# Five regroupings in a 12-sublayer chain: shared opening, a stacked rank product, reordered bounds, a slab's low part on GpSimd, a quartered last store

### What does this kernel compute?

```python
def first_block(x, ...):                 # 2 layers: HGRN mixer, then sparse attention
    h = x
    for layer in range(2):
        h = h + mixer(rms_norm(h, attn_norm[layer]))
        h = h + conv_ffn(rms_norm(h, ffn_norm[layer]))
    return rms_norm(h, final_norm)       # followed at once by the next block's first norm

def second_block(x, ...):                # 2 layers: hybrid mixer, then gated linear attention
    h = x
    for l in range(2):
        g = norm_g[l]
        h = h + 0.5 * rms_norm_2(swiglu(rms_norm_2(h, g[0]), ...), g[1])
        hn = rms_norm_2(h, g[2])
        m = even_mixer(hn) if l == 0 else odd_mixer(hn)   # stick-breaking heads || conv; GLA
        h = h + rms_norm_2(m, g[3])
        h = h + 0.5 * rms_norm_2(swiglu(rms_norm_2(h, g[4]), ...), g[5])
    return h

def odd_mixer(h, w_in, w_gate, b_gate, ...):
    q, k, v, r, g_lr = split(h @ w_in)                    # g_lr: 16 columns, the "rank"
    g = log_sigmoid(g_lr @ w_gate + b_gate) / 16.0
    ...
```

### What does the change do?

Five things. (1) In the beginning, ScalarE squares one half of each token block and VectorE the other; each of the two makes four of the eight scaled chunks; VectorE also rounds the last pair; the first slab arrives in two halves, and the products on it run half by half, into two banks. (2) The 16 rank columns of the gated linear attention: the high part and the low part are put side by side as 32 columns, multiplied by both halves of the split activations in one product of 512 columns, and added up behind it. Only these columns are split. (3) In the hybrid mixer the last two bounds of the stick-breaking heads go ahead of the attended low part, and the first part of the output projection runs the high products of both chunks before the low ones. (4) At the border with two norms the next slab's low part is made by GpSimd instead of VectorE. (5) The last 512 columns of the output are updated and stored in two quarters.

```diff
 # (1) ScalarE and VectorE, beginning
+            def whole_first(k):
+                act.wait_ge(turned, NK // 2 + k // 2 + 1)
+                act.activation(by_block(first_x[:, k, :]), turned_chunk(k), ACT.Copy, scale=col("attn_norm", k)).then_inc(x_whole_act, 1)
...
-            for g in PAIRS:
+            for k in (2, 3, 6, 7):
+                whole_first(k)
+            for g in PAIRS[:3]:
                 split_first(g)
...
+            def square_first(tb):
+                at = slice(0, 512)
+                dve.wait_ge(x_in[tb], 16)
+                dve.tensor_tensor_reduce(words(512 * tb, 512), h[:, tb, at], h[:, tb, at], 1.0 / D, EPS, ALU.mult, ALU.add,
+                                         ssq_eps[:, tb:tb + 1]).then_inc(rms_eps, 1)
...
-            for k in range(NK):
+            for k in (0, 1, 4, 5):
                 whole_first(k)
-            for g in PAIRS:
+            for g in PAIRS[:3]:
                 split_first(g)
+            high_first(PAIRS[3])
+            split_first(PAIRS[3])
 # TensorE, beginning
-            keep_warm(6)
+            keep_warm(3)
...
-            for b in range(2):
-                for k in range(NK):
-                    pe.wait_ge(x_whole, k + 1)
+            for part, rows_in_ in enumerate((top_rows_in, raw_full[0])):
+                pe.wait_ge(rows_in_, 16)
+                for b in range(2):
+                    for k in range(part * HALF_K, part * HALF_K + HALF_K):
...
 # (2) rank columns
-                    features(2, 2, 0, GATE_RANK, 0).then_inc(slab_used[2], 1)
+                    for k in range(NK):
+                        ins = pe.matmul(ps[0:2 * GATE_RANK, 2, :], w_hi[2][:, k * SLAB:k * SLAB + 2 * GATE_RANK],
+                                        x_pair[:, k, :, :].rearrange("p x t -> p (x t)"), start=k == 0, stop=k == NK - 1)
+                    ins.then_inc(slab_used[2], 1)
...
-                    dve.tensor_copy(la["rank"], ps[0:GATE_RANK, 2, 0:SEQ]).then_inc(gate_rank, 1)
+                    dve.tensor_reduce(la["rank"], ps[0:2 * GATE_RANK, 2, :].rearrange("p (x t) -> p t x", x=2), AX_X, ALU.add)\
+                        .then_inc(gate_rank, 1)
 # (3) hybrid
-                    attended_low(0)
                     stick_bound(6)
                     stick_bound(7)
+                    attended_low(0)
...
 # (4) border with two norms: VectorE, then GpSimd
-            joint_block(0, lambda: low_part(FFN_SLOTS[1][3], 0))
+            joint_block(0)
+            lows.skip(FFN_SLOTS[1][3], 1)
...
-            split_normed(0, "norm_g_2", 0, {2: first_gained, 4: lambda: low_part(FFN_SLOTS[1][3], 1), 6: lambda: gained_half(1, 1)})
+            split_normed(0, "norm_g_2", 0, {2: first_gained, 6: lambda: gained_half(1, 1)})
...
-            ffn_elsewhere(2)
+            pool.wait_ge(h_gained, 2)
+            low_one(FFN_SLOTS[2][1])
 # (5) end
-                    for tb in range(NTB):
-                        gain_block(tb, FFN_SLOTS[5][1], 4.0 * EPS)
-                        add_normed_block(tb)
+                    gain_block(0, FFN_SLOTS[5][1], 4.0 * EPS)
+                    add_normed_block(0)
+                    gain_block(1, FFN_SLOTS[5][1], 4.0 * EPS)
+                    add_normed_half(1, 0)
+                    for at, done in ((slice(512, 768), last_quarter), (slice(768, 1024), h_ready)):
+                        dve.scalar_tensor_tensor(h[:, 1, at], xn[:, 1, at], rstd[:, 1:2], h[:, 1, at], ALU.mult, ALU.add).then_inc(done, 1)
```

More of the change, by code:

```diff
@@ L305, in build @@
             sem("cv_tap"), sem("cv_turn"), sem("cv_ms"), sem("cv_std"), sem("cv_norm"), sem("cv_back"), sem("cv_silu"))
-        stored, x_whole = sem("stored"), sem("x_whole")
+        stored, x_whole, x_whole_act, top_rows_in = sem("stored"), sem("x_whole"), sem("x_whole_act"), sem("top_rows_in")
+        last_quarter = sem("last_quarter")
         block = ctx.enter_context(nc.Block())
@@ L318, in raw_cols, with rank_cols @@
             return raw[s][:, :].rearrange("p (c n) -> p c n", c=NK)[:, :, a:a + n]
+        def rank_cols(t, a):
+            return t[2][:, :].rearrange("p (c n) -> p c n", c=NK)[:, :, a:a + GATE_RANK]
         def raw_rows(s):
@@ L360, in gla_views @@
                 qt=words(10752, 1024), scores=words(12800, 1024), cross=words(13824, 512),
-                sq=[words(6656, 1024), words(7680, 1024)], near=words(9728, 512), rank=proj[0:GATE_RANK, 12, 0:SEQ])
+                sq=[words(6656, 1024), words(7680, 1024)], near=words(9728, 512), rank=proj[0:2 * GATE_RANK, 12, 0:SEQ])
         def dsa_views():
@@ L518, in _ @@
                 sp.dma_start(h[:, tb, :], A["x"][0, tb * P:tb * P + P, :]).then_inc(x_in[tb], 16)
-            for s in range(RING):
+            first_slab = col_slab(hgrn_in, D)
+            ring.take(0)
+            sp.wait_ge(slab_ready[0], 1)
+            sp.dma_start(raw_cols(0)[:, 0:HALF_K, :], first_slab[:, 0:HALF_K, :]).then_inc(top_rows_in, 16)
+            sp.dma_start(raw_cols(0)[:, HALF_K:NK, :], first_slab[:, HALF_K:NK, :]).then_inc(raw_full[0], 16)
+            for s in range(1, RING):
                 load(s, [(raw_cols(s), col_slab(hgrn_in, D + s * SLAB))])
@@ L562, in _ @@
                     at = slice(half * 512, half * 512 + 512)
+                    if tb == 1 and half == 1:
+                        at = slice(768, 1024)
+                        sp.wait_ge(last_quarter, 1)
+                        sp.dma_start(out[0, P:2 * P, 512:768], h[:, 1, 512:768]).then_inc(stored, 16)
                     sp.wait_ge(done, 2 * 11 - 1 + tb)
                     sp.dma_start(out[0, tb * P:tb * P + P, at], h[:, tb, at]).then_inc(stored, 16)
-            sp.wait_ge(stored, 16 * 2 * NTB)
+            sp.wait_ge(stored, 16 * (2 * NTB + 1))
         @block.gpsimd
@@ L619, in _ @@
             ffn_elsewhere(1)
-            ffn_elsewhere(2)
+            pool.wait_ge(h_gained, 2)
+            low_one(FFN_SLOTS[2][1])
+            a, b, c, d = FFN_SLOTS[2]
+            ring.skip(a, NF)
+            ring.skip(b, 1)
+            ring.skip(c, NF - 1)
+            ring.skip(d, NF - 1)
             for s in range(RING):
@@ L737, in square_first @@
                 act.wait_ge(x_in[tb], 16)
-                for part in range(2):
-                    square_half(tb, part, h[:, tb, part * 512:part * 512 + 512], D ** -0.5)
+                act.activation(squares[:, 512:1024], h[:, tb, 512:1024], ACT.Square, scale=D ** -0.5,
+                               accum_out=ssq[:, 2 * tb + 1:2 * tb + 2]).then_inc(rms_sq, 2)
                 root_of_sum(tb)
@@ L768, in split_normed @@
                 split_block(tb, EACH, [col(name, i * NK + c) for c in range(NK)], 4, at)
+            def whole_first(k):
+                act.wait_ge(turned, NK // 2 + k // 2 + 1)
+                act.activation(by_block(first_x[:, k, :]), turned_chunk(k), ACT.Copy, scale=col("attn_norm", k)).then_inc(x_whole_act, 1)
             def split_first(g):
-                act.wait_ge(x_whole, g.stop)
+                pair = g.start // 2
+                if pair % 2:
+                    act.wait_ge(x_whole_act, pair + 1)
+                else:
+                    act.wait_ge(x_whole, pair + 2)
                 act.activation(x_hi[:, g, :], first_x[:, g, :], ACT.Copy).then_inc(x_hi_done, 1)
@@ L971, in _ @@
                 act.wait_ge(slab_used[s], ring.uses[s])
-                at, bank = slice(s * 512, s * 512 + 512), 4 + s if s else FIRST_BANK
-                act.activation(la["k"][:, at], ps[:, bank, :], ACT.Sigmoid, scale=-1.0)
-                act.activation(la["f"][:, at], ps[:, bank, :], ACT.Sigmoid).then_inc(proj_free[s], 1)
+                at = slice(s * 512, s * 512 + 512)
+                src = ps[:, 4 + s, :].rearrange("p (b t) -> p b t", t=SEQ) if s else ps[:, FIRST_BANK:FIRST_BANK + 2, 0:SEQ]
+                act.activation(la["k"][:, at].rearrange("p (b t) -> p b t", t=SEQ), src, ACT.Sigmoid, scale=-1.0)
+                act.activation(la["f"][:, at].rearrange("p (b t) -> p b t", t=SEQ), src, ACT.Sigmoid).then_inc(proj_free[s], 1)
             columns(n_first, n_rows, 2)
@@ L1134, in _ @@
                 if l == 1:
-                    high_one(2)
+                    u, full = ring.take(2)
+                    act.wait_ge(raw_full[2], full)
+                    act.wait_ge(slab_used[2], u + 1)
+                    act.activation(rank_cols(w_hi, 0), rank_cols(raw, 0), ACT.Copy).then_inc(hi_done[2], 1)
                 high_one(3, 2 - l)
@@ L1224, in _ @@
                     la = gla_views()
-                    act.dma_start(w_gate[0:GATE_RANK, :], A["gla_w_gate_2"][0]).then_inc(gate_in, 16)
+                    for part in range(2):
+                        act.dma_start(w_gate[part * GATE_RANK:(part + 1) * GATE_RANK, :], A["gla_w_gate_2"][0]).then_inc(gate_in, 16)
                     high_one(0)
@@ L1327, in whole_first, with high_first @@
                     .then_inc(x_whole, 1)
+            def square_first(tb):
[3 more added lines that the diff above has]
```

(70 more changed lines are left out.)

### What does the profiler show before the change?

The page is one execution under the profiler, slowest core; times in us unless marked ns, Lnnn a source line. Parts: engine busy times, 40 slices in busy tenths (PEclk is TensorE's granted clock), DMA queues, the critical chain, the costliest instruction groups (busy, mean ns, idle before and its releaser), DMA issues.

```text
span 1580.0 us, 25439 instructions
## 1 busy us (share of the span) xinstructions
PE 1567.7 (99%) x9666; PEld 1356.6 (86%) x9669; DVE 1179.6 (75%) x1798; ACT 854.0 (54%) x1208; POOL 96.4 (6%) x44
## 2 busy tenths in 40 slices
PE   9999999999999999999999999999999999999998
PEld 7888888899888888888889788888888888888887
DVE  5897787897678878766689676667666677776665
ACT  5445655576566558444465854447444475464443
POOL 0000000004400000000019300000000000000000
PEclk9999999999999999999999999999999999999999
DMA  9533666662445553655666255564655654345552
GB/s 293 201 125 120 194 193 212 216 198 87 147 160 186 187 213 132 220 192 193 215 170 207 81 175 202 189 216 149 203 190 193 206 207 138 132 162 189 190 190 80
DMA packets 209278, 282.60 MB, mean 179 GB/s; under 512 B 7084, under 2 KB 177059, under 8 KB 209203
## 3 DMA queue, kind: packets, MB, share of 16 engines
q1 hardware_dynamic: 207715, 277.39, 52.8%
q10 hardware_dynamic: 1488, 4.17, 0.8%
HBM read 280.10 MB, written 1.44 MB: 178 GB/s over the span
## 4 chain that ended last, share of the span: by engine, by line
PE 93%; DVE 4%; ACT 2%; issue 1%; DMA 0%; DVEq 0%; ACTq 0%
PE ps L2407 26%; PE ps L2414 14%; PE ps L2187 13%; PE ps L2188 13%; PE ps L2189 13%; PE ps L2199 3%; PE ps L2194 3%; PE ps L2195 3%; PE ps L2312 1%; PE ps L2559 1%; PE ps L2734 1%; DVE w_lo L1433 1%; DVE x_pair L1317 1%; DVE ps L2055 0%; PE ps L2615 0%
## 5 line engine op out<-in xcount | busy, mean ns | idle before, releaser
L659 ACT ACTIVATE w_hi<-raw 128x2048 fp32r<-128x2048 f32 (+1 forms) x252 | 477.8, 1904 | 165.3 <-PE ps L2414 94.4
L1544 DVE TENSOR_TENSOR w_lo<-raw,w_hi 128x2048 fp32r<-128x2048 f32 x162 | 371.0, 2290 | 187.6 <-ACT w_hi L659 187.3
L2407 PE MATMUL ps<-x_pair,w_hi 128*128 128x512 f32 x1792 | 427.0, 390 | 0.0
L2407 PEld LDWEIGHTS ps<-x_pair,w_hi 128*128 128x128 f32 x1792 | 332.5, 188 | 66.5
L2414 PEld LDWEIGHTS ps<-x_pair,w_lo 128*128 128x128 f32 x1792 | 229.7, 191 | 8.7
L2414 PE MATMUL ps<-x_pair,w_lo 128*128 128x256 f32 x1792 | 232.5, 283 | 0.0
L1433 DVE TENSOR_TENSOR w_lo<-raw,w_hi 128x2048 fp32r<-128x2048 f32 x76 | 172.3, 2278 | 35.9 <-ACT w_hi L659 35.0
L2187 PE MATMUL ps<-w_hi,g_hi 128*128 128x512 f32 x480 | 187.5, 391 | 0.0
L2188 PE MATMUL ps<-w_lo,g_hi 128*128 128x512 f32 x480 | 187.5, 391 | 0.0
L2189 PE MATMUL ps<-w_hi,g_lo 128*128 128x512 f32 x480 | 186.7, 389 | 0.0
L1571 DVE TENSOR_REDUCE arena<-ps 128x256 f32<-128x512 f32 x224 | 146.7, 683 | 9.9 <-PE ps L2414 7.6
(11 more groups left out here) (224 smaller groups left out, 1930.0 us busy)
## 6 DMA issues: line engine op xcount, KB each, us to landing
raw<-in_ffn_w_in SPq DMA_DIRECT2D x80, 1024.0 KB, 5.0
raw<-in_ffn_w_out SPq DMA_DIRECT2D x44, 1024.0 KB, 4.8
raw<-in_ffn_w_up SPq DMA_DIRECT2D x40, 1024.0 KB, 5.0
raw<-in_ffn_w_down SPq DMA_DIRECT2D x22, 1024.0 KB, 5.1
raw<-in_hgrn_w_in SPq DMA_DIRECT2D x16, 1024.0 KB, 8.0
raw<-in_gla_w_in SPq DMA_DIRECT2D x12, 1024.0 KB, 5.2
raw<-in_ffn_w_in SPq DMA_DIRECT2D x16, 512.0 KB, 4.6
raw<-in_dsa_w_in SPq DMA_DIRECT2D x6, 1024.0 KB, 5.2
```

The source lines that it names most:

```text
L659: act.activation(w_hi[slot][:, 0:n], raw[slot][:, 0:n], ACT.Copy).then_inc(hi_done[slot], 1)
L1544: dve.tensor_tensor(w_lo[slot][:, :], raw[slot][:, :], w_hi[slot][:, :].bitcast(F32), ALU.subtract)\
L2407: pe.matmul(ps[:, bank, :], w_hi[s][:, at:at + P], x_pair[:, k, :, :].rearrange("p x t -> p (x t)"), start=k == 0, stop=False, skip_group_ ...
```

### How long did it take before?

| | |
|---|---|
| time, median of three | 1582.0 us |
| the profiled execution: time, span | 1581.99 us, 1580.0 us |
| TensorE busy | 1567.7 us (99%) |
| VectorE busy | 1179.6 us (75%) |
| ScalarE busy | 854.0 us (54%) |
| GpSimd busy | 96.4 us (6%) |
| granted TensorE clock, mean | 0.999 |
| DMA queue q1 | 277.39 MB, 52.8% of 16 engines |
| chain that ended last | PE 93%, DVE 4%, ACT 2% |

### What did the forecast say?

TensorE, busy 1567.7 of 1580.0 us, was taken to bound the kernel. Gains of 1.6 + 0.6 + 1.0 + 1.1 + 0.1 = 4.4 us gave 1577.6 us, between 1575.4 and 1579.9.

### What happened to the run time?

The edit hardly moved the run time (+0.14%).

The changed kernel takes 1584.24 us (median) against 1582.02 us before: slower by 0.14%, ratio 1.0014 with a 95% interval of 1.0008 to 1.0020. One of its 22 executions took 5264.37 us, more than three times as long as any other, and is left out of the ratio. The profiled execution's span is 1582.6 us, before it was 1580.0 us.

What follows compares the result with a forecast made beforehand.

Steps and rivals of the forecast that it cites:

- the border: Where two norms stand in a row: moving the next slab's low part to GpSimd wins 1.6 of 2.0 us of TensorE waits.
- The strongest way to the other side: GpSimd's slab far slower beside VectorE or late, first loads holding the beginning: border loses 4 us, rest wins 2, 1584 us.
- Rank columns: In the gated linear attention: 24 products of 256 columns become 8 of 512, saving 1.2 us, counted as 1.0 us.
- Hybrid: In the hybrid mixer: last two bounds ahead of the attended low part shrink the 0.8 us softplus wait, counted as 0.6 us.
- the 0.1 us at the end: At the kernel's end: a smaller last store behind the same VectorE work wins about 0.1 us.
- Beginning: At the kernel's start: squares, scaled chunks and splits shared between ScalarE and VectorE bring an earlier norm, about 1.1 us.

### Why was the prediction wrong?

**The main cause: at the border GpSimd's subtraction held up VectorE's norm, and TensorE with it.** I had forecast 1577.6 us and a gain; it came out at 1584.24 us, against 1582.02 us before. A change of 0.14% lies within the 0.2% to which I had given a chance of 0.22, but it goes the other way than forecast. For the border, where two norms stand in a row, I reasoned that the next slab's low part is VectorE work in front of the norm, so moving it to GpSimd frees the norm, and that GpSimd's 4.6 us end before TensorE wants the slab; I counted 1.6 us gained. The last step was true: no wait for the slab is left. The step that failed is the one before it: I took the two engines as independent, and the 1.6 us became a loss. GpSimd's subtraction (4.54 us) started 0.09 us ahead of a 128x1 sum on VectorE, which then took 4.46 us instead of 0.16 us and ended with it. Before the change VectorE's own piece took 1.49 us there, and delayed the reciprocal behind it by only some 0.7 us, because ScalarE took the root at the same time. Moving the border's part alone into the old kernel cost 3.7 us (1585.70 us); undoing it alone in the changed kernel gave 4.4 us back (1579.88 us, faster than before by 2.0 us, ratio 0.9989 with an interval of 0.9980 to 0.9998). The border accounts for the whole loss, and without it the change is a gain.

**What holds what.** With the sums written with one tensor and a column as scalar, they ran beside GpSimd in 0.22 and 0.28 us (0.21 and 0.27 us with GpSimd idle), and the f32 scaling from SBUF to SBUF behind them was held instead (3.98 us for two halves that take 0.88 us alone). With GpSimd's work cut into four instructions, the sums were held for 1.22 and 1.19 us, one piece each. So the hold depends on the kind of VectorE instruction and lasts for one GpSimd instruction. The Trainium skill, SBUF — State Buffer, section "Who interferes with whom", says that a VectorE instruction with two SBUF inputs contends with a GpSimd instruction that reads SBUF, that scaling and copying can do so as well in a mode that uses both ports, and that the one that comes second is blocked for the whole instruction. The traces agree with 4.46, 3.98 and 1.22 us; that the scaling ran in such a mode no run here shows.

**It could have been seen before.** The old kernel's trace has one such hold:

```profile
887.29 4.60 POOL L574 TENSOR_TENSOR w_lo<-raw,w_hi 128x2048 fp32r<-128x2048 f32 x1 [8.77 <-ACT w_hi L659]
888.09 0.69 DVE L1795 TENSOR_TENSOR x_pair<-ps,x_pair 128x512 fp32r<-128x512 f32 x1 [0.92 <-ACT x_pair L1147]
890.82 1.36 DVE L2132 TENSOR_TENSOR x_pair<-arena,x_pair 128x256 fp32r<-128x256 f32 x1 [2.04 <-ACT x_pair L1211]
```

The last row, a 128x256 subtraction on VectorE with two inputs in SBUF, took 1.36 us, the three like it about 0.41 us; it started while GpSimd ran and ended 0.3 us behind it (892.18 against 891.89 us). The row above it is the same operation on twice the elements, but with one input in PSUM, and it passed beside the same GpSimd instruction in 0.69 us: so here the inputs decide, and not the operation. VectorE's work beside GpSimd elsewhere in that trace mostly has an input in PSUM, or only one tensor, and shows no such stretch. I read GpSimd's duration but not what VectorE would run beside it.

**The wait cost more than its length.** TensorE's 4.24 us replaced 1.9 us of waits, 2.3 us more. Behind it the granted clock was at 0.50 to 0.65 for some 4 us (0.50 is 1.2 of 2.4 GHz). Between the same two instructions ahead of the border and behind it the profiled execution takes 3.5 us longer than before, so that by difference some 1.2 us went with the clock; the times gave 3.7 and 4.4 us. The profiled execution of the change also reached the border 1.2 us later than the one with the border undone, at a lower clock in the beginning. With the one-tensor sums the waits were 3.2 and 1.2 us, the clock stayed at 1.00 in the profiled execution, and the kernel took 1583.06 us. With GpSimd's work in four pieces the waits were only 2.4 and 0.8 us, but the clock fell to a mean of 0.57 over 4 us. So the length of the wait alone does not tell whether the clock falls. The Trainium skill, TensorE: Matmul & The Clock Gate, section "What's actually happening", says that a TensorE left idle falls back to the lower of two clocks; the trace with the 4.24 us wait agrees, and in the one with the 3.2 us wait the clock stayed.

**The strongest way to the other side was named, but with the wrong engine.** I wrote that the time could rise to 1584 us if GpSimd's slab took far longer beside VectorE's work, or came late, and if the beginning hung on the first loads. That this time was nearly met is luck, for the mechanism was not met: GpSimd took 4.54 us, as fast as anywhere, and VectorE stood still.

**Rank columns: right.** I counted 1.0 us for 8 products of 512 columns instead of 24 of 256. In the traces the next work starts 2.81 us after the first of the 24, and 1.85 us after the first of the 8.

**Hybrid: right.** I counted 0.6 us for the bounds ahead of the attended low part; TensorE's wait for the softplus went from 0.8 to 0.2 us. Rank columns, hybrid and last store without the rest took 1580.47 us, 1.5 us less than before, for the 1.7 us that I had summed; the 0.1 us at the end doesn't show in the profile.

**Beginning: over-sized, and its reason partly wrong.** I expected 1.1 us. By the times it is worth about 0.6 us when the border is undone (1579.88 against 1580.47 us). I held that the first products' run was stretched by waits for the scaled chunks that it multiplies; it is as long with the chunks shared as without (7.14 us), so the chunks did not stretch it. I also held that the next slab waits for its low part, and that was right: its products start 0.10 us after the low part is done, before (17.35 us) as in the changed beginning. What did come earlier, in the profiled execution with the border undone, whose clock stayed at 1.00 here, was the second block's norm (its scaling starts at 7.82 instead of 8.14 us): the first products start at 9.57 instead of 9.87 us, the next slab's low part at 14.25 instead of 14.96 us, and the products on it at 16.64 instead of 17.35 us. VectorE puts the second block's square, which waits for its load until about 6.1 us, ahead of the first block's scaling, so that this scaling starts at 6.9 us instead of 6.6 us. And with three instead of six warming products (products of constants that only keep TensorE at work) TensorE stands idle before the transposes. In the profiled execution of the change the clock fell there and 16 transposes took 3.57 instead of 1.95 us; in the one with the border undone, which has the same beginning, they took 2.08 us. I had not weighed this. With six warming products the kernel took 1583.85 us, so that it is not where the loss lies.

What stays open: how often the clock falls in the beginning, since only the profiled executions show where it falls; what decides whether it falls behind a wait; and whether GpSimd could make this slab at another place without holding VectorE, which was not tried.

### What carries over to other kernels?

Before work moves from VectorE to GpSimd, list what VectorE does while GpSimd runs. In these traces an instruction with two tensors in SBUF, even a sum of 128x1, and f32 scaling of 128x512 from SBUF to SBUF waited for the end of a GpSimd instruction that had started before them. If one of these lies on the chain to the engine that bounds the kernel, the move costs up to GpSimd's whole duration. Where VectorE read PSUM it was not held; cut into pieces, the GpSimd work cost one piece per held instruction (1582.81 us, still no gain over the 1582.02 us before, while the kernel that left the work on VectorE took 1579.88 us). A longer wait of a busy TensorE is priced with the clock that can fall behind it, here some 1.2 us on top of a 4.24 us wait.

### What was unexpected?

That a 128x1 addition waits for a whole GpSimd instruction: 4.46 us instead of 0.16 us. That VectorE, once held, comes in between two back-to-back GpSimd instructions (1.22 us, then 1.19 us), and GpSimd's four pieces then take 5.14 us together instead of 4.54 us. And that the same beginning ran its transposes at a clock of 0.50 in one execution and at 1.00 in another, behind idle gaps of 1.1 and 0.6 us in the first and of 1.2 us in the second; and that at the border it fell with waits of 2.4 and 0.8 us and stayed after one of 3.2 us.
